# A two-layer streaming-encoder trunk in fp32 on one core: doubling of C on ScalarE, a copy-out and a spread of B moved in the order, rounding steps halved and moved

## The chip, the cores and the metric

The kernel runs on one core of one Trainium2 chip. The time is the device time of one execution in microseconds (us), and the figure for the kernel is the median of its runs: 945.01 us before the change (three runs: 944.76, 945.01 and 951.5 us). The work of the core is spread over TensorE (matrix products, PE in the profile), VectorE (DVE), ScalarE (ACT), GpSimd (POOL) and SyncE (SP), which issues nearly all the loads. Each engine executes its own list of instructions in order and waits at semaphores for the others.

## What is computed

Two layers over 256 tokens of width 1024. Cut to what matters here:

```
for l in range(2):
    mod = silu(c) @ w_mod[l] + b_mod[l]                 # six vectors of 1024
    h = rmsnorm(x) * (1 + scale1) + shift1
    proj = h @ w_in[l]                                  # su, q, k, v, ca, cb, three gates
    y_attn = window_attention(q, k, v) @ w_attn_o
    y_conv = conformer_conv(ca, cb) @ conv_pw_w
    y_ssm  = glu(s5_ssm(su, A, B, C))
    x = x + g1 * ((gate_a*y_attn + gate_c*y_conv + gate_s*y_ssm) @ w_out[l])
    h2 = rmsnorm(x) * (1 + scale2) + shift2
    x = x + g2 * ((silu(h2 @ w_gate) * (h2 @ w_up)) @ w_ffn_out[l])
return rmsnorm(x)
```

The state-space branch (`s5_ssm`) is run in chunks of four steps. Its matrices B and C come from memory in the order of their groups and are turned, multiplied with powers of A (sines, cosines and exponentials of a step length) and spread onto block diagonals before they can be used. For both layers this preparation is woven into the main stream of work.

## The kernel before

**The main stream.** A layer is a list of 66 blocks (`NAMES`): su0, su1, q0, q1, kv, cb0, ca0, cb1, ca1, then gates and branch projections, the output projection wo0 to wo3, and the FFN: fg0, fu0, fg1, fu1, fo0, fg2, fu2, fo1, ... fg10, fu10, fo9, fo10 (fg: gate product, fu: up product, fo: output product). Each block has 1 MB of weights. The products are done in a rounded format in three parts (high x high, high x low, low x high), so each block takes the same steps:

1. SP loads the weights into one of four tiles `raw` (L588). The load waits until the block that had the tile before has been rounded by VectorE. The modulation weights `w_mod` use the same four tiles.
2. ScalarE rounds them: `whi <- raw` (`hi`, L1171).
3. VectorE takes the rest: `wlo <- raw - whi` (`lo`, L1554). `lo` of block i+2 is issued in step i and waits for TensorE's block i, since there are only two `wlo`. The text calls steps 2 and 3 the rounding and the rest.
4. TensorE multiplies: 48 matmuls of 256 columns or 24 of 512 (`hi_lo`, L614 to L616; the first block of a layer L900 to L912; layer 1's side-by-side gate and up products L980 and L981).
5. `post` on ScalarE and VectorE takes the result out of PSUM.

The order on every engine is that of the program text: for each block `side(l, 2i)`, the rounding of a later block, `side(l, 2i+1)`, `post`. Tables of block or half-block numbers (`B_AT`, `ROUND_AT`, `B_SPREAD_AT`, ...) say where the preparation stands.

**The preparation of B and C.** C lands in half of `uc` (`load_c`, L503), and GpSimd copies it into the other half, so that each row stands twice (L1132). `prep_round` (L847) lets TensorE turn it: rounds 0 and 1 are C's two parts, rounds 2 to 9 are B's eight. `round_copy` lets ScalarE copy each round out of PSUM (C L1247, L1248; B L1240). A round may start when the copy of the round two before is done, since two PSUM banks take turns in layer 0. B's source is computed on VectorE (`b_source`, L1647 to L1649) and spread by ScalarE (`b_spread`, L1255). For layer 1 the step lengths and sines (`prep_steps`, L1231 to L1233, with two table loads) and the factors on VectorE (`b_factor`, L1607 to L1628, 20 small instructions) come inside layer 0's FFN, around fu1, fo0 and fg2.

**The first block of layer 0** (su0, in `main_block`): 16 matmuls with the high halves (L900), then rounds 0 and 1 of C, then 16 matmuls with `wlo` (L908), then 16 with the low part of h (L912).

**Layer boundary.** After fo10 of layer 0, VectorE adds four pieces to x, ScalarE squares each piece (`mean_square`), then rounds su1's weights of layer 1, copies the inverse root (`rinv_copy`, L1215), and both normalise (`norm` L1746 and L1752, `norm_hi` L1210). VectorE then takes su1's rest.

**The up product's `post`** on VectorE: take the rest of the block two later, then multiply the up product with silu of the gate (L1946), then, when ScalarE has rounded it (`bhi`, L1419), take its rest (`blo`, L1948). For layer 1 the two halves of the up product are first summed (`add_sides`, L1883).

```
            for l in range(DEPTH):
                pool.wait_ge(vec_tr, l + 1)
                ...
                pool.wait_ge(s_cc[l], 32)
                once = csrc.rearrange("p a c (g n) -> p (a c) g n", g=2)
                nc.gpsimd.tensor_copy(once[:, :, 1, :], once[:, :, 0, :]).then_inc(c_twice, 1)
```

Of the kernel before, what the change touches and what calls it, by code (L numbers as in the profile page):

```python
# [284 lines left out]
def trunk(nc, A, out):  # L285
    with ExitStack() as ctx:
# [77 lines left out]
        csrc = uc_flat[:, 0:1024].rearrange("p (a c n) -> p a c n", a=2, c=CT)  # L364
        bsrc = [ca[:, a].rearrange("p t s i -> p (t s) i") for a in range(2)]
# [31 lines left out]
        s_hi, s_unit, s_modused, s_modacc = sem("hi_ready"), sem("unit_ready"), sem("mod_weights_used"), sem("mod_accumulated")  # L397
        s_lo = {"pool": sem("lo_ready_pool"), "dve": sem("lo_ready_dve")}
# [211 lines left out]
        def _(pe):  # L610
# [268 lines left out]
            def main_block(l, i, middle):  # L879
# [10 lines left out]
                if n == 0 and kind in ("su", "fg"):  # L890
# [229 lines left out]
        def _(pool):  # L1120
# [3 lines left out]
            for l in range(DEPTH):  # L1124
# [4 lines left out]
                nc.gpsimd.memset(prod[:, :, :], 0.0).then_inc(ct_zero, 1)  # L1129
                pool.wait_ge(s_cc[l], 32)  # L1130
                once = csrc.rearrange("p a c (g n) -> p (a c) g n", g=2)
# [24 lines left out]
        def _(act):  # L1156
# [6 lines left out]
            def hi(mi):  # L1163
# [7 lines left out]
                fn(whi[mi % N_HI][:, :], raw[SLOT[item]][:, :], ACT.Copy).then_inc(s_hi, 1)  # L1171
# [249 lines left out]
            def side(l, t):  # L1421
# [27 lines left out]
                if l == 0 and t in ROUND_AT[0]:  # L1449
                    for n in ROUND_AT[0][t]:  # L1450
                        round_copy(0, n)
# [26 lines left out]
            hi(1)  # L1478
            for n in range(2):
                round_copy(0, n)  # L1480
            for l in range(DEPTH):
                for i in range(NB):
                    side(l, 2 * i)
                    if i in BEFORE_NORM:

                        fn(unused[:, :], consts[:, 7:8], ACT.Sqrt)
                    if i < NB - 1:
                        hi(l * NB + i + AHEAD)
                    else:
# [12 lines left out]
                    if l + 1 < DEPTH and i == PREP_AT + 1:  # L1502
# [649 lines left out]
```

## Time and profile before

| | |
|---|---|
| median of three runs | 945.01 us |
| the profiled execution: its time | 953.21 us |
| its span, first to last instruction | 951.4 us |
| busy: TensorE, VectorE, ScalarE, GpSimd | 909.5, 709.5, 480.5, 19.9 us |
| mean granted TensorE clock | 0.992 |
| loaded from memory | 194 MB, 205 GB/s over the span |

The profile is one execution, recorded on the chip. "Busy" is the time in which an engine has an instruction under way. Starts are in us from the first instruction. A wait is an idle stretch of one engine with the instruction of another that ended it. The chain is followed back from the last instruction, at each step to what released it. The granted clock is the share of its full 2.4 GHz at which TensorE was allowed to run; 0.50 is its lower level of 1.2 GHz.

### The profile page before, as it was taken

Reading aid. Unit: us, or ns where it says so; the run is one execution under the profiler, and the core shown is the slowest. Engines: PE = TensorE matmul, PEld = TensorE weight load, DVE = VectorE, ACT = ScalarE, POOL = GpSimd, SP = SyncE. Lnnn points to the kernel's source line nnn. Section 1 sums busy time; section 2 is a strip of 40 time slices with the busy share of each in tenths; the row PEclk is TensorE's granted clock in tenths of the full one; section 3 lists DMA queues with packets and bytes.
Section 4 is the critical chain, followed back from the end, with each engine's and each line's share of the span. In section 5 each row is a group of like instructions: output and inputs, shape, how many; then the busy total and the mean of one; then the engine's idle time right before and its main releaser. Section 6 shows DMA issues by size and latency. Waiting matters only on the chain.

```text
span 951.4 us, 15656 instructions
## 1 busy us (share of the span) xinstructions
PE 909.5 (96%) x6575; PEld 767.0 (81%) x6575; DVE 709.5 (75%) x940; ACT 480.5 (51%) x600; POOL 19.9 (2%) x14
## 2 busy tenths in 40 slices
PE   5799999999999999999999999999999999999996
PEld 2598986767677989989997999777777888888885
DVE  3773998999667677866678487999967775666666
ACT  4574347732745566546336324684374544343434
POOL 2200000000000000000000000000000000000001
PEclk9899999999999999999999999999999999999998
DMA  8974365646886647876793924354878545655631
GB/s 355 253 229 135 134 210 189 232 136 253 288 284 210 238 150 242 311 250 221 243 328 96 266 90 134 133 163 147 290 265 313 195 157 190 207 177 181 199 107 45
DMA packets 128565, 196.10 MB, mean 206 GB/s; under 512 B 30729, under 2 KB 90641, under 8 KB 122351
## 3 DMA queue, kind: packets, MB, share of 16 engines
q1 hardware_dynamic: 126119, 194.89, 61.3%
q8 instruction: 52, 0.85, 0.4%
q10 hardware_dynamic: 2376, 0.21, 0.2%
q14 instruction: 18, 0.15, 0.1%
HBM read 194.02 MB, written 1.06 MB: 205 GB/s over the span
## 4 chain that ended last, share of the span: by engine, by line
PE 69%; DVE 19%; DMA 5%; issue 3%; ACT 2%; SPq 1%; POOL 1%; ACTq 0%; DVEq 0%
PE bank L614 16%; PE bank L616 15%; PE bank L615 15%; PE bank L980 8%; DVE wlo L1554 5%; DVE yc L1849 5%; PE bank L981 4%; DMA raw<-in_w_mod 3%; PE bank L652 2%; PE bank L718 2%; PE bank L847 1%; DMA uc<-in_ssm_c_im 1%; PE bank L900 1%; PE bank L742 1%; POOL uc L1132 1%
## 5 line engine op out<-in xcount | busy, mean ns | idle before, releaser
L1554 DVE TENSOR_TENSOR wlo<-raw,whi 128x2048 fp32r<-128x2048 f32 (+1 forms) x135 | 302.5, 2242 | 169.6 <-PE bank L616 86.0
L1171 ACT ACTIVATE whi<-raw 128x2048 fp32r<-128x2048 f32 x132 | 251.0, 1909 | 124.8 <-DMA raw<-in_w_in 57.3
L614 PE MATMUL bank<-hb,whi 128*128 128x256 f32 x592 | 170.9, 289 | 4.0 <-DVE wlo L1554 4.0
L616 PE MATMUL bank<-hb,wlo 128*128 128x256 f32 x592 | 168.1, 284 | 0.0
L615 PE MATMUL bank<-hb,whi 128*128 128x256 f32 x592 | 168.1, 284 | 0.0
L614 PE MATMUL bank<-whi,bhi 128*128 128x512 f32 x304 | 121.6, 400 | 2.1 <-DVE blo L1948 1.1
L614 PEld LDWEIGHTS bank<-hb,whi 128*128 128x128 f32 x592 | 114.1, 193 | 6.8 <-DVE wlo L1554 4.6
L980 PE MATMUL bank<-hb,whi 128*128 128x512 f32 x336 | 119.0, 398 | 0.0
L616 PE MATMUL bank<-whi,blo 128*128 128x512 f32 x304 | 118.7, 391 | 0.0
L615 PE MATMUL bank<-wlo,bhi 128*128 128x512 f32 x304 | 118.7, 390 | 0.0
L615 PEld LDWEIGHTS bank<-hb,whi 128*128 128x128 f32 x592 | 114.1, 193 | 0.4
L616 PEld LDWEIGHTS bank<-hb,wlo 128*128 128x128 f32 x592 | 114.1, 193 | 0.0
L614 PE MATMUL bank<-whi,hb 128*128 128x512 f32 (+1 forms) x272 | 106.7, 392 | 3.2 <-DVE wlo L1554 2.1
L616 PE MATMUL bank<-whi,hb 128*128 128x512 f32 (+1 forms) x272 | 102.8, 378 | 0.0
L615 PE MATMUL bank<-wlo,hb 128*128 128x512 f32 (+1 forms) x272 | 102.6, 377 | 0.0
L1849 DVE SCALAR_TENSOR_TENSOR yc<-uc,tapv,yc 128x256 f32<-128x256 f32 x240 | 97.6, 479 | 2.7 <-ACT yc L1318 2.4
L981 PE MATMUL bank<-hb,wlo 128*128 128x256 f32 x336 | 94.3, 281 | 0.0
L980 PEld LDWEIGHTS bank<-hb,whi 128*128 128x128 f32 x336 | 63.1, 188 | 15.6
L614 PEld LDWEIGHTS bank<-whi,bhi 128*128 128x128 f32 x304 | 57.1, 188 | 21.7 <-issue 9.2
L614 PEld LDWEIGHTS bank<-whi,hb 128*128 128x128 f32 x272 | 51.2, 188 | 22.7 <-issue 7.8
L616 PEld LDWEIGHTS bank<-whi,blo 128*128 128x128 f32 x304 | 57.1, 188 | 12.7
L615 PEld LDWEIGHTS bank<-wlo,bhi 128*128 128x128 f32 x304 | 57.2, 188 | 10.6
(276 smaller groups left out, 1133.1 us busy)
## 6 DMA issues: line engine op xcount, KB each, us to landing
raw<-in_w_mod SPq DMA_DIRECT2D x48, 1024.0 KB, 6.2
raw<-in_w_ffn_in SPq DMA_DIRECT2D x44, 1024.0 KB, 5.1
raw<-in_w_in SPq DMA_DIRECT2D x38, 1024.0 KB, 6.9
raw<-in_w_ffn_out SPq DMA_DIRECT2D x22, 1024.0 KB, 5.0
raw<-in_w_out SPq DMA_DIRECT2D x8, 1024.0 KB, 7.6
raw<-in_w_in SPq DMA_DIRECT2D x16, 256.0 KB, 4.6
raw<-in_ssm_glu_b SPq DMA_DIRECT2D x4, 1024.0 KB, 6.2
raw<-in_ssm_glu_a SPq DMA_DIRECT2D x4, 1024.0 KB, 5.3
```

The lines of the kernel that those rows point to most:

```text
L614: mm(o, w_hi, a_hi, start=start, stop=False, skip_group_check=True)
L615: mm(o, w_hi, a_lo, start=False, stop=False, skip_group_check=True)
L616: return mm(o, w_lo, a_hi, start=False, stop=stop, skip_group_check=True)
L652: last = mm(b_mod[32 * q:32 * q + 32, :], cact32[:, k, :], weights[:, q * 512:(q + 1) * 512], start=(k == 0 and (l, ng) != (1, 1)), stop=( ...
L718: last = mm(o, bl[r, a, STEPS - 1 - j, k, :], u_ssm[r, k, j * NC:(j + 1) * NC], start=(k == 0 and (a, j) == STEP_TERMS[0]), stop=(j == 0), ...
L742: last = mm(b_out[k // 2][r:r + 32, c0 + 1:c0 + NC], ca[:, a, j, 4 * k + 2 * half + q, :], s[:, a, q, k, 0:NC - 1], start=False, stop=(a = ...
L847: last = nc.tensor.transpose(round_bank(l, n)[:, k * P:(k + 1) * P], src, ident[:, :])
L980: mm(o[c][:, :], w8[0][:, k, c * P:(c + 1) * P], hb[:, k, :], start=(k == 0), stop=False, skip_group_check=True)
L981: last = mm(o[c][:, 0:T], w8[1][:, k, c * P:(c + 1) * P], hhi[:, k, :], start=False, stop=(k == DK - 1), skip_group_check=True)
L1171: fn(whi[mi % N_HI][:, :], raw[SLOT[item]][:, :], ACT.Copy).then_inc(s_hi, 1)
L1554: part = V.tensor_tensor(wlo[mi % N_LO][:, n], raw[SLOT[("main", *divmod(mi, NB))]][:, n], whi[mi % N_HI][:, n].bitcast(F32), ALU.subtract)
L1849: last = V.scalar_tensor_tensor(out=yc[:, c, :], in0=uc[:, c, k:k + T], scalar=w, in1=yc[:, c, :], op0=ALU.mult, op1=ALU.add)
```

## The change

The change has six parts.

- **C's doubling in layer 0** goes from GpSimd to ScalarE, behind the rounding of su1's weights. Layer 1's stays on GpSimd.
- **Rounds 0 and 1** on TensorE go behind the 16 matmuls with `wlo` of su0.
- **B's first copy-out** in layer 0 (rounds 2 and 3, in step q0) goes in front of the rounding of kv's weights on ScalarE.
- **Layer 1's preparation in layer 0's FFN**: ScalarE's sines go behind the rounding of fu2's weights, VectorE's factors behind fu2's rest, B's two sources one block later, and the spreads behind fo1's step: the first stands in front of `post` of fu2 (the rounding of the up product), the second behind `post` of fg3.
- **At the layer boundary** su1's rounding is done in halves, the first between the second and third square, the second behind the fourth. VectorE takes the first half's rest in front of the norm, the second half's behind it.
- **The last up product** of each layer (fu10) is multiplied in front of fo10's rest.

```
@@ tables
-B_AT = [{}, {PREP_AT + 2: (0,), PREP_AT + 4: (1,)}]
+B_AT = [{}, {PREP_AT + 3: (0,), PREP_AT + 5: (1,)}]
+FIRST_B_ROUND = min(ROUND_AT[0])
-B_SPREAD_AT = [{0: 0, 2: 1}, {PREP_AT + 3: 0, PREP_AT + 5: 1}]
+B_SPREAD_AT = [{0: 0, 2: 1}, {PREP_AT + 6: 1}]
@@ TensorE, main_block, first block
                     if mi == 0:
-                        for r in range(2):
-                            prep_round(0, r)
                         pe.wait_ge(s_lo[lo_engine(0)], LO_NO[(0, 0)] + 1)
                         for k in range(DK):
                             ...
+                        for r in range(2):
+                            prep_round(0, r)
@@ GpSimd
                 nc.gpsimd.memset(prod[:, :, :], 0.0).then_inc(ct_zero, 1)
+                if l == 0:
+                    continue
                 pool.wait_ge(s_cc[l], 32)
@@ ScalarE, hi
+                n = slice(0, 2048) if half is None else slice(1024 * half, 1024 * half + 1024)
+                fn(whi[mi % N_HI][:, n], raw[SLOT[item]][:, n], ACT.Copy).then_inc(hi_half if half == 0 else s_hi, 1)
@@ ScalarE, main program
             hi(1)
+            act.wait_ge(s_cc[0], 32)
+            fn(once[:, :, 1, :], once[:, :, 0, :], ACT.Copy).then_inc(c_twice, 1)
             for n in range(2):
                 round_copy(0, n)
                 ...
+                    if (l, 2 * i + 1) == (0, FIRST_B_ROUND):
+                        for n in ROUND_AT[0][FIRST_B_ROUND]:
+                            round_copy(0, n)
                     if i < NB - 1:
                         hi(l * NB + i + AHEAD)
                     else:
                         for p in range(4):
                             mean_square(2 * l + 2, p)
-                        hi(l * NB + i + AHEAD)
+                            if p in (1, 3):
+                                hi(l * NB + i + AHEAD, p // 2)
+                    if l + 1 < DEPTH and i == PREP_AT + 2:
+                        prep_steps(l + 1)
                     side(l, 2 * i + 1)
+                    if l + 1 < DEPTH and i == PREP_AT + 4:
+                        b_spread(l + 1, 0)
                     ...
                     post(l, i)
-                    if l + 1 < DEPTH and i == PREP_AT + 1:
-                        prep_steps(l + 1)
@@ VectorE, main program
+                    if NAMES[i] == ("fu", NF - 1):
+                        up_product(l, i)
                     if i < NB - 1 and NAMES[i] != ("wo", 3):
                         if i != NB - 2:
                             lo(l * NB + i + AHEAD)
                     ...
                     post(l, i, (1,) if NAMES[i][0] in EARLY else (0, 1))
+                    if l + 1 < DEPTH and i == PREP_AT + 2:
+                        b_factor(l + 1)
                     ...
-                    if l + 1 < DEPTH and i == PREP_AT + 1:
-                        b_factor(l + 1)
@@ VectorE, layer boundary
                         root(2 * l + 2, 1)
+                        lo((l + 1) * NB + 1, 0)
                 ...
                     norm(l + 1, "su", 2 * l + 2, scale1, M_SH1)
-                    lo((l + 1) * NB + 1)
+                    lo((l + 1) * NB + 1, 1)
```

`up_product` holds what `post` did for the up product up to the multiplication, and `post` calls it for all other fu blocks, at the same place as before. `PREP_AT` is fg1.

TensorE in the first block of layer 0, before (`hb` is h, rounded; `uc` is C, doubled):

```order
L896 MATMUL bank<-ones,ident 128x64
L900 MATMUL bank<-hb,whi 128x256 x2
L847 MATMUL bank<-ident,uc 128x128 x8
L908 MATMUL bank<-hb,wlo 128x256 x16
L912 MATMUL bank<-hb,whi 128x256 x16
```

and now:

```order
L899 MATMUL bank<-ones,ident 128x64
L903 MATMUL bank<-hb,whi 128x256 x2
L909 MATMUL bank<-hb,wlo 128x256 x16
L850 MATMUL bank<-ident,uc 128x128 x8
L915 MATMUL bank<-hb,whi 128x256 x16
```

The eight transposes of C stand 16 matmuls later; nothing else moves on TensorE in the whole program.

ScalarE in layer 0's FFN, before: `whi2` is fg2's rounding, `bhi` that of fu1's product, `pw` the sines, `whi0` fu2's, `whi1` fo1's, and `gate` silu of fg2:

```order
L1171 ACTIVATE whi2<-raw0 128x2048
L1419 ACTIVATE bhi<-gate 128x512
L1231 ACT_TABLE_LOAD
L1231 ACTIVATE pw<-pw 128x80
L1232 ACT_TABLE_LOAD
L1232 ACTIVATE pw<-pw 128x80
L1233 ACTIVATE pw<-pw 128x80
L1171 ACTIVATE whi0<-raw1 128x2048
L1171 ACTIVATE whi1<-raw2 128x2048
L1409 ACT_TABLE_LOAD
L1409 ACTIVATE gate<-bank0 128x512
```

and now:

```order
L1176 ACTIVATE whi2<-raw0 128x2048
L1424 ACTIVATE bhi<-gate 128x512
L1176 ACTIVATE whi0<-raw1 128x2048
L1236 ACT_TABLE_LOAD
L1236 ACTIVATE pw<-pw 128x80
L1237 ACT_TABLE_LOAD
L1237 ACTIVATE pw<-pw 128x80
L1238 ACTIVATE pw<-pw 128x80
L1176 ACTIVATE whi1<-raw2 128x2048
L1414 ACT_TABLE_LOAD
L1414 ACTIVATE gate<-bank0 128x512
```

fu2's rounding stands in front of both table loads and the three sine and exponential instructions; VectorE's list has fu2's rest (`wlo1<-raw1,whi0`) in front of the 20 instructions of `b_factor` in the same way.

VectorE at the layer boundary, before: `rinv` are the inverse roots, `wlo0` is su0's rest of layer 1, `wlo1` su1's:

```order
L1554 TENSOR_TENSOR wlo0<-raw0,whi0 128x1024
L1734 RECIPROCAL rt<-rt 128x1
L1737 TENSOR_SCALAR rinv<-ident,rt 128x128
L1746 SCALAR_TENSOR_TENSOR h<-bank1,scale1,kT 128x256 x2
L1746 SCALAR_TENSOR_TENSOR h<-bank3,scale1,kT 128x256 x2
L1746 SCALAR_TENSOR_TENSOR h<-bank4,scale1,kT 128x256 x2
L1746 SCALAR_TENSOR_TENSOR h<-bank5,scale1,kT 128x256 x2
L1752 SCALAR_TENSOR_TENSOR hb<-h,modv,hb 128x256 x8
L1554 TENSOR_TENSOR wlo1<-raw1,whi1 128x2048
```

and now:

```order
L1570 TENSOR_TENSOR wlo0<-raw0,whi0 128x1024
L1750 RECIPROCAL rt<-rt 128x1
L1753 TENSOR_SCALAR rinv<-ident,rt 128x128
L1570 TENSOR_TENSOR wlo1<-raw1,whi1 128x1024
L1762 SCALAR_TENSOR_TENSOR h<-bank1,scale1,kT 128x256 x2
L1762 SCALAR_TENSOR_TENSOR h<-bank3,scale1,kT 128x256 x2
L1762 SCALAR_TENSOR_TENSOR h<-bank4,scale1,kT 128x256 x2
L1762 SCALAR_TENSOR_TENSOR h<-bank5,scale1,kT 128x256 x2
L1768 SCALAR_TENSOR_TENSOR hb<-h,modv,hb 128x256 x8
L1570 TENSOR_TENSOR wlo1<-raw1,whi1 128x1024
```

Half of su1's rest stands in front of the norm, between the last inverse root and the first row of h.

## Rows read from the trace of the kernel before

**Rows 1.** The page, part 1: busy us, share of the span, instructions.
```profile
PE 909.5 (96%) x6575; PEld 767.0 (81%) x6575; DVE 709.5 (75%) x940; ACT 480.5 (51%) x600; POOL 19.9 (2%) x14
```

**Rows 2.** TensorE's waits, whole program: who, releaser, us in total, times, longest.
```profile
PE bank L614 <- DVE wlo L1554: 7.1, 6, 2.1
PE bank L847 <- POOL uc L1132: 6.5, 1, 6.5
...
PE bank L614 <- DVE blo L1948: 1.1, 1, 1.1
```

**Rows 3.** The chain that ended last, 3 to 135 us: start, us, what.
```profile
44.36 1.97 PE bank L847 x8
...
49.30 1.92 PE bank L912 x16
...
59.87 0.87 PE bank L847 x8
...
71.10 0.87 PE bank L847 x8
```

**Rows 4.** TensorE by stretches: length, busy us (instructions), granted clock, DMA share, GB/s.
```profile
44.36:46.33 1.97, 1.97 (x9) 0.50 1.28 257
...
344.19:351.52 7.33, 7.33 (x48) 0.77 0.49 155
336.21:342.10 5.89, 5.89 (x49) 1.00 0.28 97
```

**Rows 5.** GpSimd's two copies and one VectorE instruction, timeline: start, us, instruction.
```profile
43.87 1.51 DVE L1649 TENSOR_TENSOR gate<-gate 128x1024 f32<-128x1024 f32 x1
...
37.25 7.05 POOL L1132 COPY uc<-uc 128x512 f32<-128x512 f32 x1 [25.97 <-DMA uc<-in_ssm_c_im]
...
314.47 1.22 POOL L1132 COPY uc<-uc 128x512 f32<-128x512 f32 x1
```

**Rows 6.** ScalarE, timeline of 30 to 85 us.
```profile
36.68 1.90 ACT L1171 ACTIVATE whi<-raw 128x2048 fp32r<-128x2048 f32 x1
...
63.66 0.60 ACT L1371 ACTIVATE h<-bank 128x512 f32<-128x512 f32 x1 [2.23 <-PE bank L616]
64.15 2.12 ACT L1255 ACTIVATE ca<-gate 64x1024 f32<-64x1024 f32 x2
66.29 1.09 ACT L1240 ACTIVATE blx<-bank 128x512 f32<-128x512 f32 x2
```

**Rows 7.** DMA issues at 45.46 us (kv) and 46.64 us (cb0): KB, us to landing.
```profile
raw<-in_w_in SPq DMA_DIRECT2D x1, 1024.0 KB, 9.0
...
raw<-in_w_in SPq DMA_DIRECT2D x1, 1024.0 KB, 10.6
```

**Rows 8.** TensorE, VectorE and ScalarE in layer 0's FFN, timeline.
```profile
344.19 0.39 PE L614 MATMUL bank<-hb,whi 128*128 128x256 f32 x1 [2.06 <-DVE wlo L1554]
...
337.95 0.24 DVE L1607 TENSOR_TENSOR pw<-pw 128x80 f32<-128x80 f32 x1 [2.62 <-ACT pw L1233]
...
341.84 2.29 DVE L1554 TENSOR_TENSOR wlo<-raw,whi 128x2048 fp32r<-128x2048 f32 x1
...
334.62 1.28 ACT L1231 ACT_TABLE_LOAD   x1
```

**Rows 9.** TensorE and VectorE at the boundary, timeline; TensorE by stretches (as rows 4).
```profile
521.71 0.39 PE L614 MATMUL bank<-hb,whi 128*128 128x256 f32 x1 [1.50 <-DVE wlo L1554]
...
510.24 1.22 DVE L1554 TENSOR_TENSOR wlo<-raw,whi 128x1024 fp32r<-128x1024 f32 x1
...
521.70:527.50 5.80, 5.79 (x48) 1.00 0.98 179
```

**Rows 10.** VectorE at layer 1's last up product, timeline.
```profile
931.93 2.29 DVE L1554 TENSOR_TENSOR wlo<-raw,whi 128x2048 fp32r<-128x2048 f32 x1 [2.16 <-PE bank L981]
934.14 0.68 DVE L1883 TENSOR_REDUCE tmp<-bank 128x256 f32<-128x512 f32 x1
...
936.24 0.69 DVE L1948 TENSOR_TENSOR blo<-gate,bhi 128x512 fp32r<-128x512 f32 x1 [0.69 <-ACT bhi L1419]
```

More of the change, by code:

```diff
@@ L364, in trunk @@
         csrc = uc_flat[:, 0:1024].rearrange("p (a c n) -> p a c n", a=2, c=CT)
+        once = csrc.rearrange("p a c (g n) -> p (a c) g n", g=2)
         bsrc = [ca[:, a].rearrange("p t s i -> p (t s) i") for a in range(2)]
@@ L397, in trunk @@
         s_hi, s_unit, s_modused, s_modacc = sem("hi_ready"), sem("unit_ready"), sem("mod_weights_used"), sem("mod_accumulated")
+        hi_half = sem("hi_half_ready")
         s_lo = {"pool": sem("lo_ready_pool"), "dve": sem("lo_ready_dve")}
@@ L1129, in _ @@
                 nc.gpsimd.memset(prod[:, :, :], 0.0).then_inc(ct_zero, 1)
+                if l == 0:
+                    continue
                 pool.wait_ge(s_cc[l], 32)
-                once = csrc.rearrange("p a c (g n) -> p (a c) g n", g=2)
                 nc.gpsimd.tensor_copy(once[:, :, 1, :], once[:, :, 0, :]).then_inc(c_twice, 1)
@@ L1161, in halves, with hi @@
                 return ap.rearrange("p (c t) -> p c t", c=2)
-            def hi(mi):
+            def hi(mi, half=None):
                 if mi >= DEPTH * NB:
@@ L1170, in hi @@
                     act.wait_ge(s_unit, used(mi - N_HI))
-                fn(whi[mi % N_HI][:, :], raw[SLOT[item]][:, :], ACT.Copy).then_inc(s_hi, 1)
+                n = slice(0, 2048) if half is None else slice(1024 * half, 1024 * half + 1024)
+                fn(whi[mi % N_HI][:, n], raw[SLOT[item]][:, n], ACT.Copy).then_inc(hi_half if half == 0 else s_hi, 1)
             def unit(l, i, n=0):
@@ L1448, in side @@
                     mix_hi(l, g)
-                if l == 0 and t in ROUND_AT[0]:
+                if l == 0 and t in ROUND_AT[0] and t != FIRST_B_ROUND:
                     for n in ROUND_AT[0][t]:
@@ L1549, in lo @@
                     return
-                dve.wait_ge(s_hi, mi + 1)
+                if half == 0 and mi == NB + 1:
+                    dve.wait_ge(hi_half, 1)
+                else:
+                    dve.wait_ge(s_hi, mi + 1)
                 if mi >= N_LO:
@@ L1883, in add_sides, with up_product @@
                 V.tensor_reduce(o, b[:, :].rearrange("p (s t) -> p t s", s=2), AX_X, ALU.add).then_inc(ffn_read, 1)
+            def up_product(l, i):
+                n = NAMES[i][1]
+                a = slice(2 * (n % 2), 2 * (n % 2) + 2)
+                if side_by_side(l, i):
+                    add_sides(l, i, 1)
+                    dve.wait_ge(ffn_read, 2 * pair_no(i) + 2)
+                    b = tmp[:, :, :]
+                else:
+                    b = halves(unit(l, i))
+                dve.wait_ge(silu_ready, l * NF + n + 1)
+                V.tensor_tensor(gate[:, a, :], b, gate[:, a, :], ALU.mult).then_inc(act_ready, 1)
             def post(l, i, parts=(0, 1)):
                 kind, n = NAMES[i]
-                if side_by_side(l, i):
+                if side_by_side(l, i) and kind == "fg":
                     add_sides(l, i, 1)
@@ L1937, in post @@
                 elif kind == "fu":
+                    if n < NF - 1:
+                        up_product(l, i)
                     a = slice(2 * (n % 2), 2 * (n % 2) + 2)
                     v = l * NF + n + 1
-                    if side_by_side(l, i):
-                        dve.wait_ge(ffn_read, 2 * pair_no(i) + 2)
-                        b = tmp[:, :, :]
-                    else:
-                        b = halves(unit(l, i))
-                    dve.wait_ge(silu_ready, v)
-                    V.tensor_tensor(gate[:, a, :], b, gate[:, a, :], ALU.mult).then_inc(act_ready, 1)
                     dve.wait_ge(act_hi, v)
@@ L2083, in _ @@
                         add_sides(l, i, 0)
+                    if NAMES[i] == ("fu", NF - 1):
+                        up_product(l, i)
                     if i < NB - 1 and NAMES[i] != ("wo", 3):
```

## The prediction, made before the changed kernel was run

> **What bounds the kernel now.** I read the page first: TensorE is busy 96% of the span, VectorE 75%, ScalarE 51% [rows 1]. So TensorE's own work sets the time, and an edit that takes nothing from it can win only where TensorE stands still or runs slowly. The next view is therefore the list of TensorE's waits [rows 2]. The reader is to see that the waits which this change can touch are few: 6.5 us at the transposes of C, which wait for GpSimd's copy; some of the six waits for a rest (`wlo`), the longest of them 2.1 us; 1.1 us at the very end, for the rest of the last up product. The third view is the chain around the start [rows 3], the fourth the granted clock [rows 4]: behind the wait of 6.5 us TensorE got half its clock, and behind the wait of 2.06 us in the FFN it did part of a block at half clock too. A wait here costs more than its own length.
>
> **Part A: the start (three edits).** Before, TensorE ends the high products of su0 6.55 us ahead of 44.36, at 37.81, and then waits for GpSimd. At half clock the eight transposes take 1.97 us (0.87 for eight elsewhere), and the 16 `wlo` matmuls reach from 46.33 to 49.30, 2.97 us (1.92 for 16 at full clock); the block ends at 51.22 [rows 3, 4]. Now the `wlo` matmuls stand in front of the transposes, and their operand is ready. They end at 37.81 + 1.92 = 39.73. ScalarE has finished su1's rounding at 38.58 [rows 6] and then doubles C, which landed at 37.2, when GpSimd began [rows 5]. The trace has no such copy on ScalarE. Its bounds: 0.60 us for another 128x512 copy, and 1.06 us, half of the pair of B's spread in short runs of 16 [rows 6]; it is nearer to the first (runs of 64), so it ends at 39.2, at the latest at 39.64, and either way ahead of 39.73. So I cost it at nothing; TensorE's 16 matmuls hide it. Then 0.87 for the transposes and 1.92 for the last 16 matmuls: the block ends at 42.52 in place of 51.22, a gain of 8.70.
>
> Some of this is lost again. ScalarE works in order, and the rounding of kv's weights cannot begin before kv's load lands at 45.46 + 9.0 = 54.46 [rows 7]. That load is issued early and does not move. Before, ScalarE came to it later and never waited. Now su1 ends at 42.52 + 48 x 0.12 = 48.28, and q0 with its rounds 2 and 3 (0.87) at 54.9. ScalarE, which has copied rounds 2 and 3 out ahead of kv (the third edit; the other way round this copy too would wait for the load), rounds kv from 54.46 to 56.4, copies q0 out (0.5) and spreads B's second half (2.1) to 59.0, then copies rounds 4 and 5 out to 60.1 [rows 6]. Behind kv's rounding in this queue stand therefore q0's copy, the spread and the copies; TensorE waits for them. It comes to rounds 6 and 7 at 54.9 + 0.87 + 24 x 0.12 = 58.7, but round 7 needs round 5's copy: it starts at 60.1 in place of 59.1. That is a new wait of about 1.0 us. Rounds 8 and 9 then start at about 63.5, before at 71.10 [rows 3]. **A gains 7.6 us**, between 5 (kv's load later by a load, below) and 8.7 (no wait). Downstream the loads are released by VectorE's rests, so they come earlier with the work.
>
> **Why the copy took so long** matters for the rivals. Layer 0's copy took 7.05 us, layer 1's 1.22, for the same form; the first ran beside an unbroken row of VectorE instructions, one of which took 1.51 us as the copy ended [rows 5]. The Trainium skill, "SBUF — State Buffer", section "Who interferes with whom", says that a VectorE instruction with two inputs in SBUF and a GpSimd instruction that reads SBUF exclude each other for the whole instruction, and that ScalarE never waits. The trace agrees. By that rule the copy takes its turn at the first gap in VectorE's row: the 12.9 us of the sum below stand as long as that gap comes as late as here, and with an early gap it is the 6.3 of rival 1.
>
> **Part B: layer 0's FFN.** Before, ScalarE began two table loads and three small instructions at 334.62, some 3.2 us, and only then rounded fu2; VectorE waited 2.62 us for the sines, did 20 small instructions from 337.95 to 341.84, and only then fu2's rest, which ended at 344.1. TensorE stood still for 2.06 us [rows 8]. fu2 then took 7.33 us in place of 5.89 because part of it ran at half clock [rows 4]: together 3.5 us. Now fu2's rounding starts at 334.62 and ends at 336.5, and its rest starts when TensorE ends fo0 (336.2) and ends near 338.9, 3 us before it is needed at 342.1. The sines move to 336.5 to 339.7, the factors to 339.7 to 343.6. What is late next: fo1's rest, behind the factors, 343.6 to 345.9; it is needed at 342.1 + 5.8 = 347.9, and so is covered by 2.0 us. B's source then stands in front of fg3's rest, which is due a block later still. The second spread now stands behind silu of fg3 and holds VectorE's first modulation sum, but the next rest waits for TensorE's fu3 anyway. If one of these covers is gone, the price is the overlap lost, under 2 us. **B gains 3.5 us**, between 2.1 (the clock falls all the same) and 3.5.
>
> **Part C: the boundary.** TensorE waits 1.50 us for su1's rest. Half of it, 1.22 us, now stands in front of the norm, in the time in which VectorE waits for the copied root anyway; the other half behind it [rows 9]. The rounding in halves lets ScalarE copy the root little earlier, since that waits for TensorE too. **C gains 1.2 us**, between 0 (the norm is held up by as much) and 1.5.
>
> **Part D: the last up product.** Before: rest 931.93 to 934.14, sum, product and ScalarE's rounding 2.1 us, then `blo` at 936.24. Now the sum and the product (0.7 each) come first and the rest behind them, from 933.3 to 935.6; ScalarE's rounding goes beside it, and `blo` starts at 935.6 [rows 10]. **D gains 0.6 us** of the 1.1 [rows 2]. Layer 0's fu10 is followed by no wait of TensorE: nothing.
>
> **Sum:** 7.6 + 3.5 + 1.2 + 0.6 = 12.9 us. The profiled execution took 953.21 us, 951.4 of it span; it would take 940.3. The median of the runs is 8.2 us under the profiled execution, and I take the gain over: 945.0 - 12.9 = **932.1 us**. The parts' lower bounds (5, 2.1, 0, 0.6) give 7.7, the upper ones 14.3: 931 to 937.
>
> **Rivals.**
> 1. *The timed runs have a shorter wait at C than the profile.* For it: the two levels of the runs, 945 and 951.5, lie about as far apart as this wait is long, and 953.2 is of the upper level. Against it: VectorE's row up to the copy's end is unbroken by its own waits, so the gap should come at the same place each time. If the copy takes 1.22 us in the timed runs, it ends at 38.5, A is worth about 1, and the sum is 6.3: 939 us, a change under 1%.
> 2. *The loads give it back.* ca0's load is released by q0's rest, about 6 us earlier than before, and runs beside kv's. Loads of that stretch land 46.64 + 10.6 - 54.46 = 2.8 us apart [rows 7]; if kv's lands that much later, TensorE's new wait is 3.8 us, longer than the 2.06 us behind which the clock fell, and another 1.4 us go as in fu2 [rows 4]. The sum is 12.9 - 2.8 - 1.4 = 8.7: 936.3 us. Against it: kv is queued ahead of ca0.
> 3. *The clock: slower than before.* TensorE starts its long row 9 us earlier, on ScalarE's heels, and could wait in several short pieces between su1 and ca0 in place of once. If each is followed by a fall of the clock, as the wait of 2.06 us was, whole blocks run at half clock. In fu2 the mean clock of 0.77 over 7.33 us is 3.4 us at half, and cost 1.44, 0.43 of each us; a block of 5.89 us would take 10.3 at half, 4.4 more [rows 4]. The six blocks from su1 to ca0 cost 26.4 us against 12.9 won: 958.5 us. It turns the sign from three such blocks on (13.2). Against it: a wait of 1.50 us at the boundary left the clock at full [rows 9], and I find one wait of 1.0 us.
>
> **Chances and range.** Forecast 0.68, rival 1 0.16, rival 2 0.12, rival 3 0.04. A measurement of this kernel can tell about 1% from no change, that is 935.6 us and 954.5 us. The forecast lies under 935.6, rivals 1 and 2 lie between, rival 3 above 954.5. Faster by over 1%: 0.68; within 1%: 0.28; slower: 0.04. The range takes in the forecast, rival 2 and rival 1: 928 to 940.5; below, it takes in the upper bounds (14.3) and a little more.
>
> **What would show it right or wrong.** Right: no wait of TensorE between 37.8 and the end of su0 (near 42.5), the granted clock at full there; rounds 8 and 9 near 63.5; a wait of about 1 us at rounds 6 and 7; no wait at fu2 and full clock behind it; su1 of layer 1 within 0.3 us of the norm's last matmul; a last wait for `blo` of 0.5 us. Wrong: a wait at rounds 6 and 7 above 2 us, ScalarE's rounding of kv long after 56.4, or a span more than 16 or less than 9 us under 951.4.

## The result, and the profile after

The kernel after takes **939.11 us** (median of 7 runs, 937.93 to 939.74), beside it the kernel before 951.1 us (7 runs, 944.08 to 952.23; four of the seven lie above 951 us, where of the first three, with their median of 945.01, only one did). The ratio is 0.9899, with a 95% interval of 0.9866 to 0.9932: 1.0% faster. Forecast were 932.1 us, and the measured time lies at the upper end of the range given, just under its bound of 940.5.

The two profiled executions differ by more than the sum said: 951.4 us of span before, 937.3 after, 14.1 us against 12.9. So nearly every term came out between the profiles, and still the time did not. The page of the kernel after, its busy line (as [rows 1]):

```profile
PE 903.7 (96%) x6575; PEld 762.7 (81%) x6575; DVE 708.8 (76%) x941; ACT 481.0 (51%) x602; POOL 12.8 (1%) x13
```

TensorE's waits of the kernel after, over the whole program (as [rows 2]):

```profile
PE bank L655 <- DMA raw<-in_w_mod: 6.9, 8, 2.2
PE bank L617 <- DVE wlo L1570: 3.9, 5, 1.7
...
PE bank L850 <- ACT blx L1245: 1.0, 1, 1.0
...
PE bank L617 <- DVE blo L1972: 0.3, 1, 0.3
```

The wait of 6.5 us for GpSimd is gone, those for a rest fell from 7.1 to 3.9 us, the last one from 1.1 to 0.3, and the new wait at rounds 6 and 7 is there: 1.0 us. The start, timeline of the kernel after (start, us, instruction, in brackets the idle time before it):

```profile
37.33 2.08 PE L909 MATMUL bank<-hb,wlo 128*128 128x256 f32 x16
39.25 1.04 PE L850 MATMUL bank<-ident,uc 128*128 128x128 f32 x8
40.04 2.15 PE L915 MATMUL bank<-hb,whi 128*128 128x256 f32 x16
...
59.35 1.11 PE L850 MATMUL bank<-ident,ca 128*128 128x128 f32 x8 [1.04 <-ACT blx L1245]
...
63.17 1.04 PE L850 MATMUL bank<-ident,ca 128*128 128x128 f32 x8
...
38.16 0.62 ACT L1485 ACTIVATE uc<-uc 128x512 f32<-128x512 f32 x1
...
54.17 1.92 ACT L1176 ACTIVATE whi<-raw 128x2048 fp32r<-128x2048 f32 x1 [0.85 <-DMA raw<-in_w_in]
...
58.61 1.09 ACT L1245 ACTIVATE blx<-bank 128x512 f32<-128x512 f32 x2
```

ScalarE doubles C in 0.62 us and is done at 38.78, before TensorE's 16 products with `wlo` end; the transposes follow without a wait. ScalarE waits for kv's load until 54.17, rounds it, and comes to the copy of rounds 4 and 5 at 58.61; TensorE waits 1.04 us for it. Rounds 8 and 9 start at 63.17, before at 71.10 [rows 3].

Two stretches of TensorE in the kernel after: the transposes with the last 16 products of su0, and most of fu2 (length; busy us and instructions of TensorE, its weight loads, VectorE, ScalarE and GpSimd; granted clock; DMA share; GB/s):

```profile
39.25:42.03 2.78, 2.78 (x27) 2.78 (x25) 2.78 (x2) 2.10 (x7) 0.00 (x0) 1.00 1.33 223
...
333.88:339.50 5.62, 5.62 (x49) 5.62 (x48) 5.42 (x10) 3.13 (x3) 0.00 (x0) 1.00 0.35 106
```

Both run at the full granted clock (1.00), where before it was 0.50 and 0.77. Layer 0's FFN, timeline of the kernel after:

```profile
328.21 1.28 ACT L1236 ACT_TABLE_LOAD   x1
...
328.26 2.29 DVE L1570 TENSOR_TENSOR wlo<-raw,whi 128x2048 fp32r<-128x2048 f32 x1 [1.15 <-ACT whi L1176]
331.54 0.24 DVE L1623 TENSOR_TENSOR pw<-pw 128x80 f32<-128x80 f32 x1 [0.98 <-ACT pw L1238]
...
335.43 2.29 DVE L1570 TENSOR_TENSOR wlo<-raw,whi 128x2048 fp32r<-128x2048 f32 x1
...
339.51 0.40 PE L617 MATMUL bank<-whi,bhi 128*128 128x512 f32 x1
```

fu2's rest runs at 328.26, ahead of the sines' wait; fo1's rest ends at 337.72 and is needed at 339.51, a cover of 1.8 us where 2.0 were forecast. fo1 itself starts 12.01 us earlier than before (339.51 against 344.19 + 7.33 [rows 4]). The boundary and the last up product, timeline of the kernel after:

```profile
498.23 1.22 DVE L1570 TENSOR_TENSOR wlo<-raw,whi 128x1024 fp32r<-128x1024 f32 x1
...
508.50 0.39 PE L617 MATMUL bank<-hb,whi 128*128 128x256 f32 x1 [0.43 <-DVE wlo L1570]
...
919.35 0.69 DVE L1912 TENSOR_TENSOR gate<-tmp,gate 128x512 f32<-128x512 f32 x1
919.96 2.29 DVE L1570 TENSOR_TENSOR wlo<-raw,whi 128x2048 fp32r<-128x2048 f32 x1
922.16 0.68 DVE L1972 TENSOR_TENSOR blo<-gate,bhi 128x512 fp32r<-128x512 f32 x1
...
923.00 0.47 PE L617 MATMUL bank<-whi,bhi 128*128 128x512 f32 x1 [0.27 <-DVE blo L1972]
```

The wait at su1 of layer 1 is 0.43 us in place of 1.50 [rows 9], the last one 0.27 in place of 1.1. Going through the same matmuls of both traces, the distance between them grows at five places: 7.7 us at the start, 0.5 at loads of w_mod between 224 and 276 us, 3.8 at fu2, 1.2 at the boundary, 0.9 at the end. That is the 14.1.

What does not fit is the other side of the comparison. The runs of before come in two groups, and the three runs shown ahead of the prediction had two of the lower one. Of the 108 runs of before that stood beside the experiments, 38 lay at 941.9 to 947.7 us and 70 at 948.8 to 953.2. The kernel after has one group. So the question was: what is shorter in a run of the lower group?

### The profile page after: what moved, and what is told of

Same layout as the page of the kernel before. It is cut to its first block, busy times and chain, and to the rows that moved or that the text cites. A ratio compares the mean times of both kernels' runs of the same rounds, so it can differ in the third digit from the quotient of the medians.

```text
span 937.3 us, 15660 instructions
## 1 busy us (share of the span) xinstructions
PE 903.7 (96%) x6575; PEld 762.7 (81%) x6575; DVE 708.8 (76%) x941; ACT 481.0 (51%) x602; POOL 12.8 (1%) x13
## 4 chain that ended last, share of the span: by engine, by line
PE 70%; DVE 18%; DMA 4%; SPq 3%; issue 3%; ACT 2%; ACTq 0%; DVEq 0%
PE bank L617 16%; PE bank L619 15%; PE bank L618 15%; PE bank L983 8%; DVE wlo L1570 5%; DVE yc L1865 5%; PE bank L984 4%; DMA raw<-in_w_mod 3%; PE bank L655 2%; PE bank L721 2%; DMA raw<-in_w_in 1%; SPq L591 1%; PE bank L903 1%; PE bank L745 1%; DVE blx L1839 1%
```

## The experiments

**What a run of the lower group looks like.** Four kernels on one chip, beside 35 runs of before: 12 low (median 944.3), 23 high (950.8). The first is the kernel before itself, with no edit.

> The kernel before itself, once more, to see in one profile and in several timed runs what its two levels (about 945 and 951.5 us) differ in. Theory 1 (the wait at C): at the lower level GpSimd's copy takes some 1.2 us in place of 7.05, TensorE's wait for it is under 1 us, no half clock follows, and the rest of the trace is as before; the levels are then 6 to 7 us apart by this place alone. Theory 2 (the clock): the wait at C is 6.5 us at both levels, and the lower level has the granted clock at full behind it and at fu2; this can be worth at most the 2.2 us lost behind C and the 1.4 us at fu2, so 3.6 us. Theory 3 (loads): the lower level has shorter waits for w_mod in the first 30 us or at 140 to 300 us. If the profile falls on the upper level again, the mean clocks of the timed runs still speak: by theory 1 the lower runs have .995 to .996 (only fu2's fall left), by theory 2 .999, by theory 3 .992 at both.

Measured: 944.82 us (12 runs, 8 of them low), and the profiled execution is one of the low ones, with a span of 943.0. Its timeline, and TensorE's waits and stretches in it:

```profile
37.57 0.88 POOL L1132 COPY uc<-uc 128x512 f32<-128x512 f32 x1 [26.29 <-DMA uc<-in_ssm_c_im]
...
37.90 0.83 DVE L1752 SCALAR_TENSOR_TENSOR hb<-h,modv,hb 128x256 fp32r<-128x256 f32 x1
...
51.92 1.03 PE L847 MATMUL bank<-ident,ca 128*128 128x128 f32 x8
...
57.02 1.11 PE L847 MATMUL bank<-ident,ca 128*128 128x128 f32 x8 [1.20 <-ACT blx L1240]
...
54.48 1.92 ACT L1171 ACTIVATE whi<-raw 128x2048 fp32r<-128x2048 f32 x1 [0.80 <-DMA raw<-in_w_in]
...
56.30 1.07 ACT L1240 ACTIVATE blx<-bank 128x512 f32<-128x512 f32 x2
```

```profile
PE bank L847 <- ACT blx L1240: 1.2, 1, 1.2
...
PE bank L847 <- POOL uc L1132: 0.2, 1, 0.2
```

```profile
38.60:48.60 10.00, 10.00 (x85) 10.00 (x86) 9.28 (x9) 7.97 (x13) 0.00 (x0) 1.00 0.99 204
336.78:342.60 5.82, 5.82 (x48) 5.82 (x49) 5.64 (x4) 2.28 (x3) 0.00 (x0) 1.00 0.59 180
```

The reader is to see three things. GpSimd's copy took 0.88 us, not 7.05 [rows 5], and TensorE waited 0.2 us for it, not 6.5. It got in between two instructions of VectorE's row, the next of which took 0.83 us in place of some 0.48. And a wait of 1.2 us for kv's load stands here already, one place ahead of the one that the prediction forecast for the kernel after: rounds 2 and 3 begin at 51.92, and rounds 4 and 5, at 57.02, wait for the copy of round 2, which ScalarE makes at 56.30, behind kv's rounding. (In the kernel after that copy stands in front of kv's rounding, and rounds 6 and 7 wait for the copies of rounds 4 and 5 instead.) Theory 1 holds for the start. At fu2 the low profile has the same wait of 2.06 us as the high one, but the full clock behind it. The mean clocks of the timed runs, .996 to .999 in the low ones and .995 in the high ones, do not decide: theory 1 expected .995 to .996 in the low ones, theory 2 .999.

Part A alone, on the kernel before (the first three parts of the change):

```diff
+            act.wait_ge(s_cc[0], 32)
+            fn(once[:, :, 1, :], once[:, :, 0, :], ACT.Copy).then_inc(c_twice, 1)
...
                     if mi == 0:
-                        for r in range(2):
-                            prep_round(0, r)
...
+                        for r in range(2):
+                            prep_round(0, r)
...
+                    if (l, 2 * i + 1) == (0, FIRST_B_ROUND):
```

> Part A alone on the kernel before: C doubled by ScalarE, rounds 0 and 1 behind the products with wlo, the first copy-out in front of kv's rounding. Theory 1: GpSimd's copy is gone, so the two levels are gone; the runs lie in one group at about 951.5 - 7.7 = 943.8 us. Theory 2 or 3: two groups remain, at about 943.8 and some 937 to 938 us.

Measured: 943.64 us (12 runs, 941.4 to 945.56), one group. That is 7.1 us under the upper group and 0.6 under the lower one.

Part B alone, on the kernel before (sines, factors, sources and spreads of layer 1):

```diff
+                    if l + 1 < DEPTH and i == PREP_AT + 2:
+                        prep_steps(l + 1)
                     side(l, 2 * i + 1)
...
-                    if l + 1 < DEPTH and i == PREP_AT + 1:
-                        b_factor(l + 1)
```

> Part B alone on the kernel before: sines and factors of layer 1 behind the rounding and the rest of fu2. Theory 1: two groups remain, each 3.8 us lower: about 947.7 and 941.2 us. Theory 2: the upper group comes down by 3.8, the lower by 2.1 (the half clock of fu2 was not in it): about 947.7 and 943 us. The stall at fu2 is gone in both.

Measured: two groups, 9 runs around 942.05 us and 3 around 948.2. That is 2.2 and 2.6 us less than before, so the wait of 2.06 and little more. The lower group lies between the two expected values (941.2 and 943), so it does not tell the theories apart.

The kernel after without part A:

```diff
-            act.wait_ge(s_cc[0], 32)
-            fn(once[:, :, 1, :], once[:, :, 0, :], ACT.Copy).then_inc(c_twice, 1)
...
+                        for r in range(2):
+                            prep_round(0, r)
                         pe.wait_ge(s_lo[lo_engine(0)], LO_NO[(0, 0)] + 1)
```

> The kernel after with part A taken back (GpSimd doubles C, rounds 0 and 1 in front of the products with wlo, the first copy-out behind kv's rounding). Theory 1: two groups, about 939.1 + 7.7 = 946.8 us and 6 to 7 us under it, 940.3. Theories 2 and 3: the groups of the kernel after, so one group at about 946.8, or a small second one at most 2.2 us under it.

Measured: two groups again, 5 runs around 938.6 us and 7 around 946.4. Its low runs are as fast as the kernel after: where the copy gets in, part A is worth nothing that these runs resolve.

**What keeps the copy out.** The kernel before with one wait more, beside 31 runs of before on another chip (15 low, median 945.1; 16 high, 951.8):

```diff
             norm(0, "su", 0, scale1, M_SH1)
+            dve.wait_ge(c_twice, 1)
             lo(1)
```

> The kernel before, with one wait more: VectorE waits for C's doubling behind the eight instructions of the norm's low part and in front of su1's rest, so its unbroken row has a gap at about 39.4 us. Theory 1a (the copy is kept out by VectorE's row, and gets in at the first gap): the copy that missed its turn ends at about 40.3 in place of 44.3, so TensorE's wait is at most some 2.5 us; the upper level near 950.7 is gone, and no run lies above about 947. Rival 1b (something else holds the copy, the loads for example, which move over 250 GB/s there): the copy still takes up to 7 us, VectorE is held until 44.3 by it, and the upper level stays at 950 us or goes up.

Measured: 945.31 us (10 runs, 944.05 to 947.75). The upper group is gone, though the highest run lies 0.75 us over the bound named. That run is the profiled one. Its copy had got in at once (0.86 us), but rounds 4 and 5 waited 2.8 us for the copy of round 2 behind kv's load, and half clock (0.50) followed for 3.41 us. A second execution of the same kernel, profiled later, caught the other case.

> One look more at the kernel before with VectorE waiting for the copy in front of su1's rest. If the copy misses its turn in the row of the low part, it ends about 40.3 us, 0.9 us behind the end of that row at 39.4, and TensorE waits for it some 2.5 us in place of 6.5; if it gets in at once, it takes 0.9 us and begins within 0.1 us of a VectorE start.

Measured: one run of 944.68 us. Timeline of this second execution:

```profile
37.12 2.57 POOL L1132 COPY uc<-uc 128x512 f32<-128x512 f32 x1 [26.01 <-DMA uc<-in_ssm_c_im]
...
35.96 3.26 DVE L1752 SCALAR_TENSOR_TENSOR hb<-h,modv,hb 128x256 fp32r<-128x256 f32 x8
39.72 2.29 DVE L1554 TENSOR_TENSOR wlo<-raw,whi 128x2048 fp32r<-128x2048 f32 x1 [0.50 <-POOL uc L1132]
```

VectorE's row ends at 39.22, and the copy ends at 39.69, 0.47 us behind it. So the work of the copy is half a microsecond; the rest of its 2.57 us, and of the 7.05 of before, is waiting for a gap. Rival 1b falls: the loads ran on, at 219 GB/s while the copy waited and 242 in the gap, and the copy ended with the gap.

Three kernels in which GpSimd's request is tied to VectorE's row, with 0, 1 and 2 small memsets to move it:

```diff
                 pool.wait_ge(s_cc[l], 32)
+                if l == 0:
+                    pool.wait_ge(hlo_ready, 5)
+                    for j in range(2):
+                        nc.gpsimd.memset(pad[:, 8 * j:8 * j + 8], 0.0)
```

> The kernel before; GpSimd's copy of layer 0 also waits for the fifth of the eight instructions of the norm's low part on VectorE, which fixes the moment of its request within VectorE's row. Theory 1a, with the phase deciding whether it gets in: nearly all runs lie in one of the two groups (about 944 or about 951 us), which by the two profiles seen so far (in at 0.06 and 0.07 us behind the start of a VectorE instruction, out at 0.15 and 0.34) should be the upper one, since the release comes some 0.15 us behind the start of the next. Rival 1b: both groups, as before, some 4 runs in 10 in the lower.

> As the kernel with the fixed request, with one small memset of GpSimd between the release and the copy, which moves the request by about 0.1 us within VectorE's row of one instruction each 0.40 us. Theory 1a: one group again; upper if the request comes 0.15 to 0.35 us behind a VectorE start, lower if it comes within 0.1 us of one. Rival 1b: both groups.

> As the kernel with the fixed request, with two small memsets between the release and the copy. Theory 1a: one group; of the three kernels with the fixed request at least one should be in the lower group and one in the upper, and the phase in the profile should say which. Rival 1b: both groups in each of the three.

Measured: 945.36, 950.91 and 951.11 us, with 6, 3 and 3 of 10 runs low. No kernel had one group only. In the three profiles the copy began 0.23, 0.26 and 0.28 us behind the start of a VectorE instruction and was long. Timeline of the one without a memset:

```profile
38.34 5.98 POOL L1137 COPY uc<-uc 128x512 f32<-128x512 f32 x1 [27.15 <-DVE hb L1757]
...
42.64 1.22 DVE L1653 TENSOR_TENSOR gate<-yc,pw 128x1024 f32<-128x1024 f32 x1
43.89 1.51 DVE L1654 TENSOR_TENSOR gate<-gate 128x1024 f32<-128x1024 f32 x1
```

The reader is to see where this copy ends: at 44.32. VectorE's instruction of 42.64 ends at 43.86, and the next begins only at 43.89; it adds up the results of the two ahead of it. This pause of 0.03 us, the first in the row, was enough: the copy ended 0.47 us behind its begin, as in the gap above. It is also where the copy of [rows 5] ended, and that of every profile, nine in all, in which it took 5.7 to 7.1 us.

A pause is not the only thing that ends the wait. VectorE in the kernel before, timeline around layer 1's copy:

```profile
312.93 2.29 DVE L1554 TENSOR_TENSOR wlo<-raw,whi 128x2048 fp32r<-128x2048 f32 x1 [0.87 <-PE bank L912]
315.14 0.22 DVE L1985 COPY vec<-bank 128x64 f32<-128x64 f32 x1
```

Layer 1's copy runs from 314.47 to 315.69 [rows 5]. It ends 0.47 us behind the rest (315.22), so it too had waited, some 0.75 us; yet here VectorE made no pause, its next instruction began at 315.14. That one reads a single operand, out of PSUM (`bank`); all instructions of layer 0's row read two from SBUF, the memory of the tiles. The same 0.47 us stands in all 18 profiles.

Six and eight memsets (eight in the diff), and one execution more of the kernel without any:

```diff
-                    for j in range(2):
+                    for j in range(8):
```

> As with eight memsets, but with six: the copy should begin about 0.01 us behind the start of a VectorE instruction, at the edge of what got in. If the phase decides, more runs are low than with two memsets (over 3 of 10); if not, some 4 of 10.

> The kernel before with the request fixed behind VectorE's fifth low-part instruction and eight small memsets in between, each some 0.03 us later: the copy should begin about 0.39 us behind the fifth instruction's end, 0.07 us behind the start of the seventh. If the phase decides, most runs are of the lower level (about 945), against 3 of 10 with two memsets; the profile's phase and length agree (begin within 0.1 us: 0.9 us long). If the phase does not decide, some 4 of 10 are low again.

> One look more at the kernel with the fixed request and no memset, of whose runs 6 of 10 were low. If the phase decides: where the copy is short, it began within 0.1 us of a VectorE start, so the release itself was later than in the first profile; where it is long, at 0.15 to 0.35. If a short copy began at 0.23 as the long one did, the phase does not decide.

Measured: with six 950.5 us, with eight 950.31 us, none of 20 runs low, beside 19 runs of before on that chip with 3 low; the execution without memsets took 952.08 us, high, its copy again 0.23 us behind a start. With six and eight the copies began 0.03 and 0.10 us behind the start of a VectorE instruction and were long all the same. Timeline of the one with eight:

```profile
39.21 0.17 POOL L1135 MEMSET pad<- 128x8 f32 x3
39.32 5.72 POOL L1137 COPY uc<-uc 128x512 f32<-128x512 f32 x1
...
39.22 0.48 DVE L1757 SCALAR_TENSOR_TENSOR hb<-h,modv,hb 128x256 fp32r<-128x256 f32 x1
```

So these two do not fit the phase that I read off the first profiles, which the other eleven fit (short at 0.06 to 0.10, long at 0.15 to 0.37). This does not settle it: the profile lets the copy begin before the memset ahead of it ends (39.32 against 39.38), so the phase is uncertain by some 0.06 us here, and none of the 6 low runs with the request fixed at 0.23 was profiled. Nor do the counts show that the moment of the request matters: none of 20 stands beside 3 of 19, and 6, 3 and 3 of 10 beside 15 of 31. What lets the copy in in one execution and not in the next stays open.

**Which edit of part A carries it.** The doubling alone, and the order on TensorE alone, each on the kernel before (beside 23 runs of it: 8 low, median 944.8; 15 high, 950.5). First the doubling:

```diff
+            act.wait_ge(s_cc[0], 32)
+            fn(once[:, :, 1, :], once[:, :, 0, :], ACT.Copy).then_inc(c_twice, 1)
```

> The kernel before with ScalarE's doubling of C alone; rounds 0 and 1 stay in front of the products with wlo. The copy ends near 39.2 us as in the kernel after, and TensorE waits for it from 37.8 to 39.3. Theory (the doubling carries part A, the order only hides 1.5 us of it): one group, 0 to 1.5 us above the kernel with all of part A (943.6), so 943.6 to 945. Rival (the order on TensorE carries it): two groups or one near 950.

Then the order:

```diff
-                        for r in range(2):
-                            prep_round(0, r)
                         pe.wait_ge(s_lo[lo_engine(0)], LO_NO[(0, 0)] + 1)
...
+                        for r in range(2):
+                            prep_round(0, r)
```

> The kernel before with rounds 0 and 1 behind the products with wlo alone; GpSimd doubles C as before. Theory: the 16 products hide 1.9 us of a late copy and nothing of an early one that ends at 38.5, so two groups remain: the lower as before (about 944), the upper 1.9 us lower if the wait of 4.6 us is still followed by half clock (about 949). Rival (the order carries part A): one group near 943.6.

Measured: the doubling alone 943.6 us (10 runs, 942.53 to 944.96), one group. Its waits at the start:

```profile
PE bank L848 <- ACT uc L1482: 1.3, 1, 1.3
...
PE bank L848 <- ACT blx L1242: 1.0, 1, 1.0
```

The order alone 949.32 us (10 runs, 946.48 to 950.6). In its profile the wait for the copy is 4.8 us, and half clock follows it; the wait, 6.5 before, is shorter by nearly the 1.92 us of 16 products:

```profile
PE bank L847 <- POOL uc L1132: 4.8, 1, 4.8
```

The doubling takes the upper group away; the order does not. The lower group that was expected of the order alone, near 944 us, did not appear: its three fastest runs lie at 946.5 to 947.7. Whether they are a low group of their own can't be told from ten, and why it would lie so high is not known. The 1.3 us that the order hides behind the doubling did not show in the medians of these runs (part A as a whole was at 943.64, on another chip).

**The wait that is left.** The kernel after with rounds 6 to 9 half a block later, beside the kernel after on the same chip:

```diff
-ROUND_AT = [{5: (2, 3), 6: (4, 5), 7: (6, 7), 8: (8, 9)},
+ROUND_AT = [{5: (2, 3), 6: (4, 5), 8: (6, 7), 9: (8, 9)},
```

> The kernel after with rounds 6 to 9 of layer 0 half a block later on TensorE and in ScalarE's copies. If the wait of 1.0 us at rounds 6 and 7 is only round 5's copy coming late behind kv's load, it goes, and the time falls by up to 1.0 us against the kernel after: 938.1. If the rounds are needed by what follows (the second spread of C, the powers), the wait comes back later and the time is as before or up to 3 us longer.

> The kernel after itself, on the same chip as the one with later rounds. One group at 938 to 940 us, since no copy of GpSimd is left in layer 0's start; if it has a second level 6 us away, the theory of the copy falls.

Measured: 937.43 us (6 runs, 936.28 to 937.73) against 938.67 us (6 runs, 937.42 to 939.3) for the kernel after. Against before the ratios are 0.9887 (0.9853 to 0.9922) and 0.9901 (0.9866 to 0.9936). The kernel after has one group on this chip too. Rounds 6 and 7, timeline of the version with later rounds, and then of the kernel after beside it:

```profile
61.38 1.03 PE L850 MATMUL bank<-ident,ca 128*128 128x128 f32 x8
```

```profile
59.21 1.12 PE L850 MATMUL bank<-ident,ca 128*128 128x128 f32 x8 [0.29 <-ACT blx L1245]
```

The wait goes, and the median falls by 1.2 us. That the one makes the other is not shown: in this profile of the kernel after the wait is only 0.3 us, and the 0.5 us by which the later rounds are ahead behind round 9 is lost at a load of w_mod near 238 us. First the version with later rounds, then the kernel after:

```profile
238.54 0.64 PE L655 MATMUL bank<-raw,cact 128*32 128x512 f32 x4 [1.65 <-DMA raw<-in_w_mod]
```

```profile
238.56 0.64 PE L655 MATMUL bank<-raw,cact 128*32 128x512 f32 x4 [0.77 <-DMA raw<-in_w_mod]
```

The 1.6 us between the two spans (935.9 and 937.5) are the half clock near 604 us in the kernel after, shown below. This is the fastest version seen, but where its 1.2 us come from, and how large the step is, six runs each leave open.

**The clock behind short waits.** The profiles of the experiments also show how often a fall follows. The kernel after, in its second profile, had half clock in layer 1, from 1.7 us behind a wait of 1.34 us on; in its first profile the same place, with 1.37 us, kept the full clock. First the second profile (columns as for the two stretches of the kernel after above):

```profile
604.43:607.84 3.41, 3.41 (x8) 2.67 (x9) 3.31 (x10) 2.70 (x12) 0.00 (x0) 0.50 0.88 306
```

and then the first:

```profile
606.00:610.00 4.00, 4.00 (x19) 2.76 (x19) 3.93 (x12) 3.28 (x12) 0.00 (x0) 1.00 0.80 262
```

All 18 profiles have this wait (1.30 to 1.40 us), and half clock followed in 3 of them. The wait of 1.7 us for a rest near 200 us, also in all 18, was followed by it in none; so the length of a wait alone does not tell.

At fu2, the wait of 2.06 us stands in 13 profiles (before and twelve experiments without part B); half clock followed in 4 of them. One of these is part A alone:

```profile
335.14:338.55 3.41, 3.41 (x17) 3.41 (x17) 3.38 (x4) 0.09 (x1) 0.00 (x0) 0.50 0.75 216
```

## Why the prediction was wrong, point by point

**The step that failed** is the last one of the sum: "The median of the runs is 8.2 us under the profiled execution, and I take the gain over: 945.0 - 12.9 = 932.1 us". The 8.2 us were not a difference that both kernels would have. They were most of part A: the profile was of the upper group, where the copy waits some 6 us for its turn, and the median of three was of the lower group, where it does not. The gain of part A was thereby taken from a time that did not hold it. Between the profiles of the two groups lie 8.4 us of span. In the low one the transposes begin 5.9 us earlier, 1.9 of half clock behind them is not lost, and 1.4 come back around the wait at rounds 4 and 5: 6.4 at the start. The rest is 1.5 at fu2 (the full clock), 0.8 at loads of w_mod and 0.3 at a short wait near 90 us, less 0.5 given back later (each rounded); so theories 2 and 3 keep a small share. From the other median, 951.1, the same sum would have given 938.2, and 939.11 was measured.

**Rival 1 was right** for the group of runs that the forecast started from, down to its number: 939 us. In the upper group the copy is as long as in the profile. Rival 1 was given 0.16, because "VectorE's row up to the copy's end is unbroken by its own waits, so the gap should come at the same place each time". The row is unbroken, and yet the copy gets in, in some 4 of 10 executions, between two instructions of it. For this there was a hint in the rows: two levels as far apart as the wait is long.

**Why the copy took so long** was read rightly, as far as it went. The copy, where it misses its first turn, takes the next at a gap in VectorE's row, and its own work is 0.47 us; a gap made by hand took the upper group away. The Trainium skill, "SBUF — State Buffer", section "Who interferes with whom", says that whoever comes first holds the pair of SBUF ports that VectorE and GpSimd share for the whole instruction, and the other blocks. The trace agrees for one instruction, but here the copy was kept out through four to eight further ones, so long as they followed one another without a pause. That ScalarE waits for no one agrees too: it doubled C in 0.62 us beside the same row.

**Part A:** 7.6 forecast, 7.7 between the profiles, 7.1 between the timed groups for part A alone. The doubling was 0.62 us, near its lower bound of 0.60; kv's rounding ended at 56.09 (forecast 56.4); the new wait was 1.04 us (about 1.0); rounds 8 and 9 came at 63.17 (about 63.5). What the sum did not see is that the lower group has a wait for kv's load of its own, 1.2 us at rounds 4 and 5. The third edit takes it away and the new wait comes in its place; since the wait for the doubling is only 0.2 us there, part A is worth 0.6 us against the lower group, little more than these runs resolve.

**Part B:** 3.5 forecast, 3.8 between the profiles, but 2.2 and 2.6 between the timed groups. The wait of 2.06 us was won in both groups; the 1.44 us of half clock were counted as certain and followed it in 4 of 13 profiles. Its own lower bound, 2.1, was the better value. No new wait for a rest came behind fu2.

**Part C:** 1.2 forecast, 1.2 found between the profiles; the wait left is 0.43 us, forecast 0.3. **Part D:** 0.6 forecast, 0.9 found there: the last `blo` no longer waits for ScalarE at all but for VectorE's rest. B, C and D together are 5.7 us in the low group and 4.4 in the high one (the kernel after without part A), against 5.3 forecast. With B's 2.2 and 2.6 taken off, 3.5 and 1.8 are left for C and D, where the profiles show 2.1; no run has C or D alone, so the 3.5 stays unexplained.

**Rival 2** fell: kv's rounding began at 54.17, not 2.8 us later. **Rival 3** fell: the wait of 1.04 us at the start left the clock at full.

## What to carry to other kernels

A profile is one execution, and a median of three is one of the groups that the runs fall into: before a gain is read off the one and taken from the other, ask whether both are of the same group, above all where the runs shown lie in two levels that differ by as much as the wait that is to go. If they are not, make the sum from the profile's own time, or forecast the new kernel group by group. A short copy on GpSimd beside a long unbroken row of VectorE instructions is a chance of that kind; giving it to ScalarE, or putting a gap in the row, took the upper group away here.

## What the runs showed of the hardware

- GpSimd's copy of 128x512 ended 0.47 us behind the moment at which VectorE let it in, in all ten profiles in which it missed its first turn in layer 0 and in all 18 in layer 1. Until then it waited, for up to 6.7 us, through instructions of VectorE with two operands in SBUF that followed one another without a pause. A pause of 0.03 us let it in; so did an instruction with one operand, from PSUM. In 3 of 13 profiles it got in between two instructions of the row (the next of these took 0.83 us in place of 0.48 in the one shown), and by their times in 38 of 108 runs; what decides this is not known.
- The same wait of TensorE is followed by half clock in one execution and not in another: 4 of 13 profiles at 2.06 us (fu2), 3 of 18 at 1.30 to 1.40 us (layer 1), none of 18 at 1.7 us (near 200 us). With a wait of 4.8 us or more for the copy the clock fell in every profile that had one, 9 of 9. What a fall gives back is therefore to be counted with its chance, not in full from one profile.
